# Value products and gate tiles set in pieces between the steps of a local attention

## What was changed

Eight value products stay ahead of the attention. The other twelve go into its steps 0 to 11, one each, and gate tiles 0 to 4 into steps 12 to 31, a quarter tile each, the sixth into steps 32 and 33 in halves. A step now runs scores, piece, turning, outputs. To free PSUM banks for the pieces, turned probabilities use bank 4 alone and outputs bank 6 alone, where each had two. The gate tiles come first in a new order, two gates are kept in SBUF until their branch, and ScalarE's rounding of weights and copies of values follow the new order.

```diff
-V_BANK = [5, 4, 0, 1] * 4 + [5, 4, 6, 7]
+V_BANK = [5, 4, 0, 1, 5, 4, 6, 7] + [5, 7] * 6
+VB = 2 * TT
+G_BESIDE, G_AHEAD = 2, 4
+G_ORDER = [(o, e) for o in range(G_AHEAD) for e in range(2)] + [
+    (0, 2), (1, 2), (4, 0), (2, 2), (4, 1), (3, 2), (4, 2)] + [(o, e) for o in (5, 6, 7) for e in range(3)]
+BESIDE_BANK = [5, 7]
+ROUND_AT = {1: 27, 6: 29, 10: 31, 14: 33, 18: 34, 22: 35, 26: 36, 30: 37}
...
-            for n in range(3, 18):
+            for n in range(3, VB):
                 value(n)
...
             def first_turn(s):
-                if s >= 2:
-                    pe.wait_ge(S("at_pt"), s - 1)
+                if s >= 1:
+                    pe.wait_ge(S("at_pt"), s)
                 for b in range(4):
-                    m = pe.transpose(pb[:, 4 + s % 2, b * P:(b + 1) * P], sc1n[:, s % 3, b * P:(b + 1) * P], mat(M_ID))
+                    m = pe.transpose(pb[:, 4, b * P:(b + 1) * P], sc1n[:, s % 3, b * P:(b + 1) * P], mat(M_ID))
...
+            def gate_piece(n, bank, chunks):
+                w = slot(n)
+                for c in chunks:
+                    m = three(pb[:, bank, :], rhigh[:, w, c, :], rlow[:, w, c, :], hS[:, 0, c, :], hS[:, 1, c, :],
+                              c == 0, c == DC - 1)
+                if chunks[-1] == DC - 1:
+                    m.then_inc(S("tile_done"), 1)
+
+            def first_fill(i):
+                if i < 12:
+                    value(VB + i)
+                    return
+                q, r = divmod(i - 12, 4)
+                if i < 32:
+                    if r == 0:
+                        pe.wait_ge(S("v_copied" if q < 2 else "g_early"), 19 + q if q < 2 else q - 1)
+                    gate_piece(T_GATE + q, BESIDE_BANK[q % 2], range(2 * r, 2 * r + 2))
+                else:
+                    if r == 0:
+                        pe.wait_ge(S("g_early"), 4)
+                    gate_piece(T_GATE + 5, BESIDE_BANK[1], range(4 * r, 4 * r + 4))
...
                     first_scores(i + 1).then_inc(S("at_scores"), 1)
-                if i == 1:
-                    value(19)
-                if i == 31:
-                    pe.wait_ge(S("at_max"), 31)
-                    linear(T_GATE, 0)
+                first_fill(i)
                 if 1 <= i <= 32:
...
                     first_turn(i - 1).then_inc(S("at_turned"), 1)
-                if i == 0:
-                    value(18)
                 if i >= 2:
                     pe.wait_ge(S("at_pt"), i - 1)
-                    if i >= 4:
-                        pe.wait_ge(S("at_out"), i - 3)
+                    if i >= 3:
+                        pe.wait_ge(S("at_out"), i - 2)
                     first_out(i - 2).then_inc(S("at_pv"), 1)
```

More of the change, by code:

```diff
@@ L83 @@
 T_VD12 = 20
-T_VA = 24
-T_VD0 = 28
+T_VD0 = 24
+T_VA = 26
 T_GATE = 30
@@ L104 @@
 W_QKNA, W_QKD = 0, 8
-W_VA, W_VD12 = 20, 24
+W_VA, W_VD12, W_VD0 = 20, 24, 28
 W_PLE = T_U
@@ L134 @@
 QK_BANK = [5, 0, 1, 6, 7]
-V_BANK = [5, 4, 0, 1] * 4 + [5, 4, 6, 7]
+V_BANK = [5, 4, 0, 1, 5, 4, 6, 7] + [5, 7] * 6
[3 more added lines that the diff above has]
+    (0, 2), (1, 2), (4, 0), (2, 2), (4, 1), (3, 2), (4, 2)] + [(o, e) for o in (5, 6, 7) for e in range(3)]
+G_AT = {key: 30 + i for i, key in enumerate(G_ORDER)}
+BESIDE_BANK = [5, 7]
+G_BANK = {2: (5, 7), 3: (4, 5), 4: (0, 1), 5: (4, 5), 6: (0, 1), 7: (4, 5)}
+ROUND_AT = {1: 27, 6: 29, 10: 31, 14: 33, 18: 34, 22: 35, 26: 36, 30: 37}
 MS_BANK = [4, 5, 7, 7, 3, 3, 7, 3]
@@ L394, in program @@
         g_row = qkd[:, 8:12, :].rearrange("p (n c) t -> p n c t", n=2)
+        g_kept = [qkd[:, 4:6, :], qkd[:, 0:2, :]]
         sc1n = sc1.rearrange("p a b -> p (a b)").rearrange("p (a b) -> p a b", a=3)
@@ L579, in pack_out, with value_src @@
                         .then_inc(S("rope_done"), 16)
-            for n in range(4, T_VD0):
+            def value_src(n):
+                return W_VD12 + n - T_VD12 if n < T_VD0 else W_VD0 + n - T_VD0 if n < T_VA else W_VA + n - T_VA
+            for n in range(4, T_GATE - 2):
                 if n == 6:
@@ L589, in _ @@
                     pack_out(n - 15)
-                tile(n, a["w"][W_QKD + n if n < T_QKNA else W_QKNA + n - T_QKNA if n < T_VD12 else
-                                W_VD12 + n - T_VD12 if n < T_VA else W_VA + n - T_VA])
-            tiles(T_VD0, 30, T_VD0)
+                tile(n, a["w"][W_QKD + n if n < T_QKNA else W_QKNA + n - T_QKNA if n < T_VD12 else value_src(n)])
             sp.wait_ge(S("v_copied"), 2 * TT)
@@ L597, in _, with gate_tile @@
             sp.dma_start(dil0, a["c_dil0"]).then_inc(S("masks_in"), 16)
-            tiles(30, 32, 30)
-            sp.wait_ge(S("v_copied"), 4 * TT)
+            def gate_tile(n):
+                o, e = G_ORDER[n - T_GATE]
+                tile(n, a["w"][T_GATE + 3 * o + e])
+            for n in (28, 29):
+                tile(n, a["w"][value_src(n)])
+            sp.wait_ge(S("v_copied"), 12)
+            sp.dma_start(vd0s[0:HD, :, :], vd0[HD:P, 0:3, :]).then_inc(S("vd0_moved"), 16)
+            sp.dma_start(vd0s[HD:P, :, :], vd0[0:HD, 1:4, :]).then_inc(S("vd0_moved"), 16)
+            for n in range(T_GATE, T_GATE + 4):
+                gate_tile(n)
+            sp.wait_ge(S("v_copied"), 20)
             for j in range(NA_BLOCKS):
@@ L605, in _ @@
                                  va[p0:p0 + 32, l // 2:TT:2, :]).then_inc(S("va_regrouped"), 16)
[L607 to L611, removed]
+            gate_tile(T_GATE + 4)
             sp.wait_ge(S("dil_stat"), 1)
@@ L619, in _ @@
                 .then_inc(S("st_moved"), 16)
+            gate_tile(T_GATE + 5)
+            gate_tile(T_GATE + 6)
             sp.wait_ge(S("dil_stat"), 8)
@@ L629, in _ @@
                                      shares[q:q + 1, :].to_broadcast([HD, T])).then_inc(S("st_moved"), 16)
+            gate_tile(T_GATE + 7)
             sp.wait_ge(S("zeroed"), 1)
             for q in range(ZQ):
-                tile(T_GATE + RING + q, a["w"][T_GATE + RING + q])
+                n = T_GATE + 8 + q
+                if n < T_OUT:
+                    gate_tile(n)
+                else:
+                    tile(n, a["w"][n])
                 sp.dma_start(gzero[q], zero[:, :].unsqueeze(1).to_broadcast([P, NK * NK * TD // (ZQ * P * ZW), ZW]))\
                     .then_inc(S("table_zero"), 16)
-            tiles(T_GATE + RING + ZQ, T_QUERY + RING, T_GATE + RING + ZQ)
+            tiles(T_GATE + 8 + ZQ, T_QUERY + RING, T_GATE + 8 + ZQ)
             sp.wait_ge(S("x_upd"), X_MIX)
@@ L959, in value, with pair_done @@
                 k, t = divmod(n, TT)
-                tile0 = (T_VD12, T_VD12 + 2, T_VA, T_VA + 2, T_VD0)[k]
+                tile0 = (T_VD12, T_VD12 + 2, T_VD0, T_VA, T_VA + 2)[k]
                 if n in (0, 2, 3):
                     pe.wait_ge(S("qk_normed"), 15 + n if n else 16)
-                if 4 <= n < 18:
+                if 4 <= n < VB:
                     pe.wait_ge(S("v_copied"), n - 3)
+                if n in (6, 7):
+                    pe.wait_ge(S("qk_normed"), 13 + n)
+                if n >= VB:
+                    pe.wait_ge(S("v_copied"), n - 1)
                 h = hu if k < 2 else (hS[:, 0, :, :], hS[:, 1, :, :])
                 by_token(pb[:, V_BANK[n], 0:2 * P], tile0, tokens_of(t), h).then_inc(S("v_done"), 1)
-                if t == TT - 1:
-                    pe.wait_ge(S("v_done"), n + 1)
-                    pe.sem_inc(S("tile_done"), 2)
+                if t == TT - 1 and n < VB:
+                    pair_done(n)
+            def pair_done(n):
+                pe.wait_ge(S("v_done"), n + 1)
+                pe.sem_inc(S("tile_done"), 2)
             def head_square(j):
@@ L1026, in attention @@
                         outp(i - 2).then_inc(S("at_pv"), 1)
-            pe.wait_ge(S("v_copied"), 16)
             pe.wait_ge(S("rope_done"), 4 * PACK * 32)
@@ L1063, in first_turn @@
             def first_turn(s):
-                if s < 2:
-                    pe.wait_ge(S("v_copied"), 18)
-                if s >= 2:
-                    pe.wait_ge(S("at_pt"), s - 1)
+                if s == 0:
+                    pe.wait_ge(S("v_copied"), 6)
+                if s >= 1:
+                    pe.wait_ge(S("at_pt"), s)
                 for b in range(4):
-                    m = pe.transpose(pb[:, 4 + s % 2, b * P:(b + 1) * P], sc1n[:, s % 3, b * P:(b + 1) * P], mat(M_ID))
+                    m = pe.transpose(pb[:, 4, b * P:(b + 1) * P], sc1n[:, s % 3, b * P:(b + 1) * P], mat(M_ID))
                 return m
             def first_out(s):
[L1075 to L1078, removed]
+                if s == 0:
+                    pe.wait_ge(S("v_copied"), VB)
+                if s == 8:
+                    pe.wait_ge(S("v_copied"), 12)
+                    pe.wait_ge(S("vd0_moved"), 2 * 16)
+                if s == NA0:
+                    pe.wait_ge(S("va_regrouped"), 16 * 16)
                 if s == NA0 - 1:
-                    mm(pb[0:32, 6 + s % 2, P:2 * P], sa.rearrange("p n h j -> p (n h j)"), mat(M_ID),
```

(91 more changed lines are left out.)

## What the kernel has to compute

```python
h = rms_norm(x, norm_mix[i])
proj = h @ w_in[i]
qa, ka, va, qd, kd, vd, gate_na, gate_dil = jnp.split(proj, splits, axis=-1)
out_na = neighbourhood_attention(qa, ka, va, na_rel_bias[i])
...
o_g, lse_g = dilated_window_attention(qd[:, :, g], kd[:, :, g], vd[:, :, g], window, dilation)
...
out_dil = jnp.sum(wts[..., None] * jnp.stack(outs, axis=2).astype(jnp.float32), axis=2)
merged = (jax.nn.sigmoid(gate_na) * (out_na @ w_branch_na[i])
          + jax.nn.sigmoid(gate_dil) * (out_dil @ w_branch_dil[i]))
x = x + merged @ w_out[i]
```

## The kernel as it stood

| | before |
|---|---|
| time, median of 3 runs | 2955.89 us (2954.28 to 2955.97) |
| span of the profiled execution | 2953.3 us |
| TensorE matmul busy | 2923.4 us, 99% of the span |
| VectorE busy | 1564.5 us, 53% |
| ScalarE busy | 1133.8 us, 38% |
| GpSimd busy | 1586.0 us, 54% |
| chain that ended last | TensorE 95% |
| granted TensorE clock, mean | 0.998 of full |

### One profiled run, no edit

One profiled execution on the slowest core, in us unless ns is written; L12 is line 12 of the kernel. 1 busy time (PEld: TensorE's weight loads), 2 busy tenths in 40 slices (PEclk: granted clock), 3 DMA queues, 4 the chain that ended last, 5 costly groups with the idle time before them and its releaser, 6 DMA issues.

```text
span 2953.3 us, 38956 instructions
## 1 busy us (share of the span) xinstructions
PE 2923.4 (99%) x14790; PEld 2517.1 (85%) x14790; DVE 1564.5 (53%) x2600; ACT 1133.8 (38%) x1649; POOL 1586.0 (54%) x1004
## 2 busy tenths in 40 slices
PE   9999999999999999999999999999999999999998
PEld 7887888888888888899999998778888888888887
DVE  5826347889982222488888864363112437631213
ACT  6556344433333333333333344454223344432332
POOL 6731443788887770288877314634444433444442
PEclk9999999999999999999999999999999999999999
DMA  4344942445455555799999943222333321123332
GB/s 149 95 141 142 316 159 86 130 143 149 142 148 143 147 146 186 258 346 361 378 365 369 356 140 114 72 72 97 96 100 93 112 72 65 50 93 100 94 99 86
DMA packets 269428, 473.32 MB, mean 160 GB/s; under 512 B 39460, under 2 KB 173508, under 8 KB 268760
## 3 DMA queue, kind: packets, MB, share of 16 engines
q1 hardware_dynamic: 234456, 403.79, 42.4%
q0 software_dynamic: 34816, 67.41, 6.4%
HBM read 405.97 MB, written 61.05 MB: 158 GB/s over the span
## 4 chain that ended last, share of the span: by engine, by line
PE 95%; issue 1%; DVE 1%; POOL 1%; DMA 1%; ACT 0%; SPq 0%; DVEq 0%; POOLq 0%; ACTq 0%
PE pb L889 30%; PE pb L891 30%; PE pb L890 30%; PE pb L1491 1%; PE pb L1070 1%; POOL s_over L746 0%; PE pb L1169 0%; PE pb L1098 0%; PE pb L1332 0%; DMA s_ring<-w 0%; PE pb L1352 0%; PE pb L1037 0%; PE pb L1341 0%; PE pb L937 0%; DMA s_ring<-ev 0%
## 5 line engine op out<-in xcount | busy, mean ns | idle before, releaser
L746 POOL TENSOR_TENSOR s_over<-s_ring,s_rhigh 128x1024 fp32r<-128x1024 f32 x273 | 665.1, 2439 | 943.1 <-ACT s_rhigh L1598 942.6
L1598 ACT ACTIVATE s_rhigh<-s_ring 128x1024 fp32r<-128x1024 f32 x527 | 558.1, 1060 | 1237.9 <-DMA s_ring<-w 501.7
L889 PE MATMUL pb<-s_over,s_rhigh 128*128 128x512 f32 (+2 forms) x2408 | 882.7, 367 | 1.2 <-DVE s_over L2288 1.1
L891 PE MATMUL pb<-s_over,s_over 128*128 128x512 f32 (+2 forms) x2408 | 879.0, 365 | 0.0
L890 PE MATMUL pb<-s_over,s_rhigh 128*128 128x512 f32 (+2 forms) x2408 | 878.9, 365 | 0.0
L889 PE MATMUL pb<-s_hS,s_rhigh 128*128 128x512 f32 (+1 forms) x1664 | 648.4, 390 | 5.1 <-DVE s_hS L2783 2.5
L891 PE MATMUL pb<-s_hS,s_over 128*128 128x512 f32 (+1 forms) x1672 | 644.5, 385 | 0.0
L890 PE MATMUL pb<-s_hS,s_rhigh 128*128 128x512 f32 (+1 forms) x1664 | 641.4, 385 | 0.0
L801 POOL DMA_INDIRECT gates<-s_arena x384 | 467.8, 1218 | 116.9 <-issue 116.9
L2288 DVE TENSOR_TENSOR s_over<-s_ring,s_rhigh 128x1024 fp32r<-128x1024 f32 x254 | 310.6, 1223 | 384.6 <-ACT s_rhigh L1598 384.3
L889 PEld LDWEIGHTS pb<-s_over,s_rhigh 128*128 128x128 f32 x2408 | 452.1, 188 | 56.6 <-DVE s_over L2288 1.4
(11 more groups left out here) (302 smaller groups left out, 2807.7 us busy)
## 6 DMA issues: line engine op xcount, KB each, us to landing
s_ring<-w SPq DMA_DIRECT2D x272, 512.0 KB, 3.6
s_ring<-eu SPq DMA_DIRECT2D x128, 512.0 KB, 4.0
s_ring<-ev SPq DMA_DIRECT2D x128, 512.0 KB, 5.8
acts<-s_arena SPq DMA_DIRECT2D x128, 256.0 KB, 4.0
gates<-s_zero SPq DMA_DIRECT2D x24, 1024.0 KB, 7.2
s_arena<-acts SPq DMA_DIRECT2D x128, 192.0 KB, 5.2
s_arena<-gates SPq DMA_DIRECT2D x128, 192.0 KB, 6.5
gates<-s_arena POOLq DMA_INDIRECT x384
```

What stands on the lines that cost most here:

```text
L746: gp.tensor_tensor(rlow[:, s, :, :], ring[:, s, :, :], rhigh[:, s, :, :].bitcast(F32), ALU.subtract).then_inc(S("w_split"), 1)
L889: mm(dst, a_high, b_high, start=start, stop=False)
L891: return mm(dst, a_low, b_high, start=False, stop=stop)
L1598: sc.activation(rhigh[:, s, :, :], ring[:, s, :, :], ACT.Copy).then_inc(S("w_high"), 1)
```

## On the chip

About level: a run takes 0.47% more time than it did.

The changed kernel takes 2968.61 us (median of 4 runs, 2968.00 to 2970.45) against 2955.63 us for the kernel before, run beside it: a ratio of 1.0047, 95% interval [1.0033, 1.0061]. It is slower by 13 us.

The account below looks back on a forecast made before the run. The prediction took TensorE to bound the kernel where the change acts, busy 99.50 of 102.80 us. From 2955.9 us, minus 4.5 for filled gaps plus 3 for changing over, it forecast 2954.5 us, range 2948.5 to 2960.

Parts of the forecast that it names:

- TensorE bounds the stretch, and its gaps return 3.3 to 4.5 us: First moved value product to second gate tile, 164.5 to 267.3 us: TensorE busy 99.50 of 102.80 us; gaps removed.
- cost what they cost before, only in another place: Twelve value products and six gate tiles, moved into the attention: unchanged cost, since no product is removed and the clock is full.
- Changing over costs 0.08 to 0.1 us a step, about 3 us: Piece between scores and turning in 34 attention steps: first 512-column product behind turned blocks takes 0.31 us, adding 2.7 to 3.4.
- The same three groups of a step (turning, outputs, scores) cost the same, and about 0.15 us behind each is not won back: Attention step of 1.81 us: about 0.15 us behind each group is the cost of leaving it, expected to stay.
- Single banks cost nothing: Attention's PSUM banks: no cost, since a step grows by 1.4 us or more and a turned tile is copied in 0.6.
- Sum of minus 4.5 plus 3: Whole kernel: 2955.9 us minus 4.5 for gaps plus 3 for changing over, about 2954.5 us; within 0.2%, chance 0.59.
- Slower if each piece paid 0.3 us: Attention steps: 34 times 0.3 or 10 us changing over against 4 us saved, 2962 us; chance of slower 0.17.
- Faster if the 0.15 us behind each group were waits, 34 times 0.2 us: Attention steps: pieces fill waits behind the groups, 34 times 0.2 us off, 2949 us; chance of over 0.2% faster 0.24.

## Review

### Why the prediction was wrong

The forecast was 2954.5 us, no difference that counts; measured were 2968.61 us, slower by 0.47%. The main cause is a load that became late. The change starts the attention's steps some 30 us earlier (the first scores at 164.34 us, before at 194.68 us), but leaves the load of the dilated mask, which VectorE needs for its first step, where it was in its queue: behind two weight tiles and a bias of 2 MB, issued at 165.49 us and landed at 175 us. TensorE stood for 7.4 us and then ran 3.3 us at half its clock. With only that load issued earlier, at 154 us, the kernel took 2958.43 us, 1.0016 of the kernel before [1.0006, 1.0025], and the clock stayed full in that stretch.

The second cause is an order on ScalarE. The new sequence of gate tiles lets TensorE make the gates of the fifth column early, but VectorE scales them only behind the merge of the fourth. ScalarE waited 10.2 us for that, with the rounding of a landed weight tile behind it in its program. TensorE idled 3.5 us and then ran at half its clock for 5.7 us. With only that rounding ahead of the wait the kernel took 2964.18 us, and the gap was gone. With both put right it took 2953.64 us, 1.0001 of the kernel before [0.9991, 1.0011]: these two waits, with the slow clock behind them, are the whole loss to within about 3 us. Putting the load right is worth 10.5 us where the rounding is already early, and the rounding 4.8 us where the load is.

Point by point:

- *TensorE bounds the stretch, and its gaps return 3.3 to 4.5 us.* True of the kernel before. But it was taken to stay true when work moves, and that is the step that failed: the sentence that the products "cost what they cost before, only in another place", with a full clock. The sum had terms for gaps filled and for changing over (what switching between a moved piece and the attention's own groups costs), and none for what the moved attention would wait for, nor for what the new order of gate tiles would make ScalarE hold back; the two waits and the slow clock behind them cost 13 to 15 us. The trace of before held the warning: the mask was issued at 177.85 us, landed 9.6 us later, and VectorE needed it at 195.44 us, so there were about 8 us of slack, and the attention was to move by 30.
- *Changing over costs 0.08 to 0.1 us a step, about 3 us.* Somewhat too high: a step with a gate piece took 0.07 us more than its parts and one with a value product 0.03, so 22 x 0.07 + 12 x 0.03 = 1.9 us (an estimate from one step of each kind).
- *The same three groups of a step (turning, outputs, scores) cost the same, and about 0.15 us behind each is not won back.* It held: with a piece in between, turning took 0.53 us from start to start, outputs 0.59 and scores 0.63, only 0.06 us less than before in all. From a 128*128 product into turning (also 128*128) nothing is lost (185.07 to 185.19 us, the usual 0.12), while behind the scores (64*128) the first 128*128 product of a piece takes 0.34 us to the next (246.32 to 246.66 us) instead of 0.23. The Trainium skill, "TensorEngine Tiling (Array Packing)", section "Key Properties", says that changing the tiling mode drains TensorE; the trace agrees as far as these starts show it. That is not the whole cost: behind the turned blocks of the second attention the first product takes 0.31 us (449.61 to 449.92 us in the trace of before) with no change from 128*128.
- *Single banks cost nothing.* No wait for a turned tile's or an output's bank shows among TensorE's waits from 160 to 460 us, in the changed kernel or in the three built from it.
- *Sum of minus 4.5 plus 3.* The attention itself, with the moved gate tiles counted in both kernels, came to 128.9 us against 130.5 before once the mask's wait was away: -1.6 us, where the sum has -1.5. That is luck in part: with 1.9 us of changing over, the gaps gave back some 3.5 us, so both terms were about 1 us too large and the errors cancel. And it is the part that never mattered.
- *Slower if each piece paid 0.3 us.* That was the wrong way to be slower; the pieces paid about 1.9 us in all.
- *Faster if the 0.15 us behind each group were waits, 34 times 0.2 us.* They were not, as the 0.06 us above shows. The 0.2 us is also not the 0.15 us of the condition, which would give 5.1 us and 2950.8 us.

### What to carry to other kernels

When work is moved to let a stage start earlier, list what that stage waits for on every queue, and read from the trace before by how much each of those loads was early; a load that was never seen in a list of waits may have had just enough cover. When tiles are made in a new order, go through each in-order engine behind them and ask what stands behind a wait that the new order makes longer. And where TensorE shows no idle time between small groups, filling the places between them wins next to nothing.

### What the runs showed of the hardware

A wait of TensorE cost more than its length here. Behind the 7.4 us of standing, products of 256 columns came at 0.21 us instead of 0.12 and the granted clock was 0.50, 1.2 GHz; with the load early the stretch was 8.9 us shorter, 1.5 us more than the idle time. The wait of 3.5 us in the merge brought 5.7 us at 0.50: thirteen products, most of them 0.43 us apart instead of 0.227, which is another 2.7 us. With the mask's load early but that same wait of 3.49 us in place, only six products ran at 0.50 (338.23 to 340.92 us), another 1.3 us, and the time from the end of the attention to the second attention's turning was 1.5 us shorter (451.76 - 292.24 = 159.5 us against 161.0): the same gap does not always cost the same. The Trainium skill, "TensorE: Matmul & The Clock Gate", section "What's actually happening", says that the throttled clock is the default and activity releases it; the drop to 0.50 behind both waits agrees with that.
